# Turning the decayed keys of a gated linear attention by a transposing DMA in place of TensorE

### What is the reference?

```python
def gla(q, k, v, log_a):
    ...
    bcum = jnp.cumsum(la, axis=2)
    b_last = bcum[:, :, -1]
    q_dec = qf * jnp.exp(bcum)
    k_inv = kf * jnp.exp(-bcum)
    k_end = kf * jnp.exp(b_last[:, :, None] - bcum)
    ...
    att = jnp.einsum('bnthk,bnshk->bnhts', q_dec, k_inv)
    att = jnp.where(mask, att, 0.0)
    o_intra = jnp.einsum('bnhts,bnshv->bnthv', att, vf)

    def step(state, xs):
        qd, ke, vc, bl = xs
        o = jnp.einsum('bthk,bhkv->bthv', qd, state)
        state = jnp.exp(bl)[..., None] * state + jnp.einsum('bshk,bshv->bhkv', ke, vc)
        return state, o
```

### What was edited?

SyncE issues one transposing DMA for each unit, from `kiT` to `kit`, once VectorE has written `kiT` and the unit before the last has been read by `U`. `T` and the copy are gone. `A` waits for the keys themselves and for bank 3 (its last reader is VectorE's masking of the scores), `U` waits for the DMA, and VectorE, before it writes `kiT` again, waits for the DMA that read it. SyncE's first three loads of the output projection that follows GLA move to after the eighth unit's transpose. `kit` is aligned to 32 bytes.

```diff
--- before.py
+++ after.py
@@ -174,6 +174,7 @@
         self.dec = [cv([4], F32) for _ in range(3)]
         self.qdT = [cv([512], BF16) for _ in range(2)]
         self.kiT = [cv([512], BF16) for _ in range(2)]
+        self.ar_off += -self.ar_off % 8
         self.kit = [cv([4, 128], BF16) for _ in range(2)]
         self.gv = [cv([4, 256], BF16) for _ in range(2)]
         self.attm = [cv([4, 128], BF16) for _ in range(2)]
@@ -266,7 +267,7 @@
         s.a_sp = sem("act_sp"); s.d_B = sem("dve_cumsum"); s.a_Ei = sem("act_Ei"); s.a_Ed = sem("act_Ed")
         s.q_dec = sem("pool_dec"); s.p_gv = sem("pe_gv"); s.a_gv = sem("act_gv")
         s.p_k = sem("pe_k"); s.d_k = sem("dve_ki"); s.p_q = sem("pe_q"); s.d_q = sem("dve_qd")
-        s.p_kt = sem("pe_kt"); s.a_kt = sem("act_kt")
+        s.kt = [sem("kit_dma%d" % i) for i in range(2)]
         s.p_A = sem("pe_att"); s.d_att = sem("dve_att"); s.p_U = sem("pe_U"); s.d_S = sem("dve_state")
         s.q_S = sem("pool_state16"); s.p_O = sem("pe_glaO")
         s.a_osq = sem("act_osq"); s.p_N = sem("pe_norm"); s.a_nl = sem("act_norm_ln"); s.a_rsb = sem("act_rsb")
@@ -382,6 +383,8 @@
         e.dma_start(out=self.gB, in_=bass.AP(sg.tensor, sg.offset, [[0, 128], [1, D]])).then_inc(s.gBl, 16)
         for l in range(2):
             for b in range(NSEQ):
+                if l == 1:
+                    self.sp_gla(e, b)
                 self.sp_out(e, l, b, 0)
                 if l == 0:
                     self.sp_out(e, l, b, 1)
@@ -453,8 +456,9 @@
         if F is not None:
             for i in range(NF):
                 self.sp_front(e, F, i)
-        for m in range(3):
-            self.sp_load(e, l, b, h, m)
+        if (l, h) != (1, 0):
+            for m in range(3):
+                self.sp_load(e, l, b, h, m)
         for m in range(NT):
             e.wait_ge(s.d_om, 32 * O + 2 * m + 2)
             sem, _ = self.stored(O, m)
@@ -463,6 +467,21 @@
                 self.sp_load(e, l, b, h, m + 3)
             if F is not None and m >= 1 and m + 7 < NT:
                 self.sp_front(e, F, m + 7)
+
+    def kit_turned(self, g):
+
+        return self.s.kt[g % 2], 16 * (g // 2 + 1)
+
+    def sp_gla(self, e, b):
+        s = self.s
+        for g in range(16 * b, 16 * b + 16):
+            e.wait_ge(s.d_k, g + 1)
+            if g >= 2:
+                e.wait_ge(s.p_U, 2 * (g - 1))
+            e.dma_start_transpose(out=self.kit[g % 2], in_=self.kiT[g % 2]).then_inc(s.kt[g % 2], 16)
+            if g % 16 == 7:
+                for m in range(3):
+                    self.sp_load(e, 1, b, 0, m)
 
     def sp_last(self, e, b):
         s = self.s
@@ -1090,21 +1109,12 @@
                 e.wait_ge(s.d_q, rg)
             self.pe_proj(e, banks[4], w[:, :, 0:128], tg).then_inc(s.p_q, 1)
 
-        def T(r):
-            rg = 16 * b + r
-            pb = banks[3][:, :].bitcast(BF16)
-            e.wait_ge(s.d_k, rg + 1)
-            if rg >= 1:
-                e.wait_ge(s.d_att, rg)
-            for i in range(4):
-                mm = e.transpose(pb[:, i * 128:(i + 1) * 128], self.kiT[rg % 2][:, i * 128:(i + 1) * 128],
-                                 self.ident_b[:, :])
-            mm.then_inc(s.p_kt, 1)
-
         def A(j):
             jg = 16 * b + j
-            e.wait_ge(s.a_kt, jg + 1)
+            e.wait_ge(s.d_k, jg + 1)
             e.wait_ge(s.d_q, jg + 1)
+            if jg >= 1:
+                e.wait_ge(s.d_att, jg)
             for i in range(4):
                 c = slice(i * 128, (i + 1) * 128)
                 mm = e.matmul(banks[3][:, c], self.kiT[jg % 2][:, c], self.qdT[jg % 2][:, c], start=True, stop=True)
@@ -1113,6 +1123,8 @@
         def U(j, pair):
             jg = 16 * b + j
             e.wait_ge(s.a_gv, 2 * jg + pair + 1)
+            if pair == 0:
+                e.wait_ge(*self.kit_turned(jg))
             if jg > 0 or pair > 0:
                 e.wait_ge(s.d_S, 4 * jg + 2 * pair)
             for n in range(2):
@@ -1176,7 +1188,6 @@
                 O(j)
             if 0 <= j + 1 < 16:
                 v(j + 1, 1)
-                T(j + 1)
             if j >= 0:
                 gate(j, 0)
                 norm(j)
@@ -1538,11 +1549,6 @@
             if 0 <= j + 1 < 16:
                 rg = jg + 1
                 gv(j + 1, 1)
-                e.wait_ge(s.p_kt, rg + 1)
-                if rg >= 2:
-                    e.wait_ge(s.p_U, 2 * (rg - 1))
-                e.activation(self.kit[rg % 2].rearrange("p a b -> p (a b)"), banks[3][:, :].bitcast(BF16)[:, 0:512], AF.Copy
-                             ).then_inc(s.a_kt, 1)
             if j + 2 < 16:
                 rg = jg + 2
                 e.wait_ge(s.d_B, rg + 1)
@@ -1865,6 +1871,7 @@
                 e.wait_ge(s.a_Ei, rg + 1)
                 if rg >= 2:
                     e.wait_ge(s.p_A, rg - 1)
+                    e.wait_ge(*self.kit_turned(rg - 2))
                 e.tensor_tensor(self.kiT[rg % 2], banks[1][:, :], self.Ei[rg % 2], op=ALU.mult).then_inc(s.d_k, 1)
                 e.wait_ge(s.p_q, rg + 1)
                 e.wait_ge(s.a_Ed, rg + 1)
```

### What did one profiled run look like?

The page is one execution under the profiler, slowest core; times in us unless marked ns, Lnnn a source line. Parts: engine busy times, 40 slices in busy tenths (PEclk is TensorE's granted clock), DMA queues, the critical chain, the costliest instruction groups (busy, mean ns, idle before and its releaser), DMA issues.

```text
span 2561.2 us, 47531 instructions; the slowest of 8 cores (2528.6 to 2561.2 us)
## 1 busy us (share of the span) xinstructions
PE 2294.4 (90%) x15530; PEld 1298.0 (51%) x15792; DVE 1524.1 (60%) x1681; ACT 1171.8 (46%) x2155; POOL 960.9 (38%) x714
## 2 busy tenths in 40 slices
PE   3799999899999989999897999767999889899977
PEld 1244844344484435655355666523555446566643
DVE  1874622577362164554286989736454438789866
ACT  3630421433041335674065666544666316566643
POOL 2310023310003322333066878721233208678850
PEclk8799999999999999999998999979999999999999
DMA  9466160884906292310857867576131266876765
GB/s 186 103 125 197 67 156 17 263 181 67 257 17 155 36 301 58 59 26 20 252 97 128 139 114 116 104 213 230 26 59 26 60 212 118 143 120 124 112 143 199
DMA packets 351323, 321.99 MB, mean 126 GB/s; under 512 B 290528, under 2 KB 290656, under 8 KB 351088
## 3 DMA queue, kind: packets, MB, share of 16 engines
q1 hardware_dynamic: 329600, 240.78, 36.7%
q0 software_dynamic: 21488, 78.16, 18.8%
HBM read 258.63 MB, written 67.11 MB: 127 GB/s over the span
## 4 chain that ended last, share of the span: by engine, by line
PE 66%; DMA 17%; ACT 7%; issue 5%; DVE 3%; POOL 1%; SPq 1%; ACTq 0%; DVEq 0%; POOLq 0%
PE bank L836 20%; PE bank L1234 12%; DMA xs_scratch<-arena 7%; PE bank L1010 7%; PE bank L1220 5%; PE bank L1070 4%; PE bank L1251 4%; PE bank L930 4%; PE bank L1268 3%; DMA arena<-xs_scratch 2%; DMA arena<-arena 2%; DMA wr<-ada_w 2%; DMA arena<-x 1%; PE bank L1057 1%; DMA wr<-pool_waT 1%
## 5 line engine op out<-in xcount | busy, mean ns | idle before, releaser
L1897 DVE TENSOR_TENSOR_SCAN arena<-arena,bank 128x2048 f32<-128x2048 f32 (+15 forms) x256 | 603.0, 2405 | 128.5 <-ACT arena L1582 128.5
L710 POOL TENSOR_TENSOR arena<-arena 128x2176 bf16<-128x2176 f32 x128 | 487.9, 3812 | 314.9 <-DVE arena L1897 292.1
L836 PE MATMUL bank<-hT,wr 128*128 128x512 bf16 x2476 | 575.9, 384 | 12.5 <-ACT hT L1389 4.5
L1010 PE MATMUL bank<-yT,ow 128*128 128x512 bf16 x2004 | 465.5, 387 | 26.2 <-DVE arena L1789 23.5
L1582 ACT ACTIVATE arena<-bank 128x512 f32<-128x512 f32 (+3 forms) x640 | 336.9, 538 | 241.0 <-PE bank L1251 139.8
L836 PEld LDWEIGHTS bank<-hT,wr 128*128 128x128 bf16 x2560 | 251.2, 99 | 300.8 <-issue 21.1
L1234 PE MATMUL bank<-hT,wr 128*128 128x512 bf16 x1474 | 385.6, 384 | 7.8 <-ACT tt L1610 4.3
L1789 DVE SCALAR_TENSOR_TENSOR arena<-bank,abT,arena 128x512 f32<-128x512 f32 x256 | 184.9, 747 | 287.8 <-PE bank L1010 134.3
L1010 PEld LDWEIGHTS bank<-yT,ow 128*128 128x128 bf16 x2048 | 202.1, 100 | 282.3 <-issue 57.7
L1234 PEld LDWEIGHTS bank<-hT,wr 128*128 128x128 bf16 x1536 | 146.1, 99 | 161.0 <-issue 12.8
L1251 PE MATMUL bank<-arena 128*128 128x512 bf16 (+3 forms) x592 | 202.7, 348 | 23.2 <-ACT arena L1574 12.3
(11 more groups left out here) (147 smaller groups left out, 2815.8 us busy)
## 6 DMA issues: line engine op xcount, KB each, us to landing
arena<-xs_scratch SPq DMA_DIRECT2D x128, 512.0 KB, 6.6
xs_scratch<-arena SPq DMA_DIRECT2D x96, 512.0 KB, 6.8
wr<-odd_in_w POOLq DMA_DIRECT2D x56, 512.0 KB, 8.8
arena<-x SPq DMA_DIRECT2D x51, 512.0 KB, 7.4
wr<-even_in_w POOLq DMA_DIRECT2D x32, 512.0 KB, 9.7
out<-arena SPq DMA_DIRECT2D x32, 512.0 KB, 4.7
wr<-ada_w POOLq DMA_DIRECT2D x24, 512.0 KB, 14.7
ow<-even_out_w POOLq DMA_DIRECT2D x8, 1024.0 KB, 27.0
```

What stands on the lines that cost most here:

```text
L710: e.tensor_tensor(self.w[m % 3], self.P[m % NP][:, 1:PW + 1], self.P[m % NP][:, 0:PW], op=ALU.subtract).then_inc(s.q_w, 1)
L836: mm = e.matmul(pb[:, :], w[:, kc, :], self.hT[:, kc, tg * 512:(tg + 1) * 512], start=(kc == 0), stop=(kc == 7))
L1010: mm = e.matmul(self.banks[obanks[n % nb]][:, :], self.ow[:, j, c * 128:(c + 1) * 128], self.yT[:, j, tg * 512:(tg + 1) * 512], start=(j = ...
L1897: e.tensor_tensor_scan(row, row, bass.AP(one.tensor, one.offset, [[512, 128], [0, hi - lo]]), 1.0, op0=ALU.mult, op1=ALU.mult).then_inc(s. ...
```

### How long did it take before?

| | before |
|---|---|
| median of 3 runs | 2586.93 us (2553.07 to 2597.92) |
| profiled execution, span of the slowest core | 2561.2 us |
| spans of the 8 cores in it | 2528.6 to 2561.2 us |
| TensorE matmul busy | 2294.4 us (90%) |
| VectorE busy | 1524.1 us (60%) |
| ScalarE busy | 1171.8 us (46%) |
| GpSimd busy | 960.9 us (38%) |
| chain that ended last: TensorE, DMA, ScalarE | 66%, 17%, 7% |

### Did it help?

The kernel now needs 0.51% more time.

The change makes the kernel slower by half a per cent: the ratio of its time to that of the kernel before is 1.0051, with a 95% interval of 1.0031 to 1.0071, which is 13 us. The median of all its 20 runs is 2570.29 us (2559.08 to 2860.75), that of 20 runs of the kernel before 2593.67 us (2550.24 to 2921.67). The two medians stand the other way round because some executions of either kernel, more of the one before, fell in a disturbed state of the chip; the ratio leaves those out. The profiled executions show no difference in span (2557.7 us after, 2561.2 us before), since the work ahead of GLA, which the change does not touch, was 8 us shorter in that execution of after (956.9 us up to the first `la` matmul, median of the cores, against 965.2). So the place has to be looked for by stage.

What follows compares the result with a forecast made beforehand. TensorE was taken to bound the gated linear attention stage. From 2586.93 us it took 7 for the removed transposes and added 0 to 2 for delayed turns, giving 2580 us, range 2549 to 2599 us.

Steps and rivals of the forecast that it cites:

- 7 us less: GLA stage, both sequences: removing transposes and copy gains 0.23 us a unit, about 7 us over 32 units.
- What bounds the stage, and what the removal gives: GLA units: TensorE sets the pace, busy 54.51 of 56 us; a unit gains 0.23 us, not 0.82.
- How long a turn takes alone: Transposing DMA of 128x512 elements in each GLA unit: estimated 2 to 4 us to landing, hidden.
- 0 to 5 us in all: GLA stage: bursts of weight loads beside the transposing DMA may delay a few turns, costing this much in total.
- a window of 7.4 us: Each GLA unit after the change: time from VectorE's key product to the state matmul; 7.6 us before.
- the rival of the prediction: GLA: DMAs land at 9.7 us, stopping TensorE 2.3 us a unit, 74 us, about 2653 us; over 2% slower given 0.07.

### Why was the prediction wrong?

It forecast 7 us less, and the kernel became 13 us slower. The median of 2570.29 us lies in its range of 2549 to 2599 us all the same; that is the width of the range, which came from the spread of three times, and no merit of the mechanism.

In what follows a unit is one head and 512 tokens of GLA, 16 a sequence; a turn is the transposing DMA of a unit's keys; and a calm unit is one whose turn nothing waited for.

**What bounds the stage, and what the removal gives.** The prediction said that TensorE sets the pace, and that of the four transposes (0.23 us) and the copy (0.59 us) only the first counts, 0.23 us a unit, since ScalarE's other work is released by TensorE's gate matmuls. This held: a calm unit went from 14.05 to 13.83 us in the mean of all cores, and TensorE's idle time before the small gate matmul stayed, at 0.22 us after 0.28. With the weight loads held back so that no turn was late, the two stages fell from 234.2 and 234.0 us to 229.0 and 231.4 us, 7.8 us in all, and the kernel was 0.36% faster than before (0.13 to 0.58%). The forecast 7 us are there, with a little luck: 5.6 us of the 7.8 lie between the first and the last norm matmul of the stages, and the rest in their beginnings, which differ by some 3 us between the cores of one kernel.

**How long a turn takes alone.** The prediction estimated 2 to 4 us from the larger transposing DMAs of the next stage, 4.5 us for 128x2176 elements. It is 2.5 us with the DMA engines free, in a window of 7.2 us from its issue to the state matmul that reads it. This held too.

**What the weight loads beside it cost: the step that failed.** The prediction put "0 to 5 us in all" on a few turns that the weight loads delay, and its sum took only 0 to 2 of them. Measured, the late turns cost 17.4 us: the two stages are 239.7 and 238.1 us with them, and 229.0 and 231.4 us with the loads held back. The main cause of the slower kernel is this: in two units of each sequence a turn lands after 8 to 13 us instead of 2.5, since GpSimd's burst of weight loads is on the same DMA engines. On the profiled core the turn of unit 6 was issued at 1054.16 us, while two loads of 1024 KB and the last of three of 512 KB were still moving; it landed after 10.94 us, 0.3 us behind the last load, and held TensorE for 3.84 us. With these loads cut to one eighth, and the turns untouched, no turn took over 5.5 us on any core, units 1 and 6 of the first sequence went from 18.37 and 20.61 us to 13.75 and 13.81, and the kernel was 0.41% faster than before instead of 0.51% slower. With all bytes kept and the loads only held back until a turn had landed it was 0.36% faster. The bursts stood in the trace of the kernel before: its weight loads for this layer have 8.8 us (512 KB) and 19.3 us (1024 KB) to landing. These were the numbers to put beside a window of 7.4 us, and not the 4.5 us of a turn in a stage with other traffic. The prediction did name turns that wait behind weight loads, but only as a rival in which all 32 units lose 2.3 us; it happened in 4 units of the 32.

Why a turn is hit so hard the trace shows in part. 32 turns added 347008 - 329600 = 17408 packets to SyncE's queue, all of them under 512 B, so 544 for a turn. The loads beside it have 976 packets for 3.67 MB, 3.8 KB each. Of the 544 packets of unit 6's turn one had moved 3.8 us behind its issue, where a calm turn has moved all of its own after 2.5 us; then 244 moved from 1058 to 1063 us while the loads moved 256; and the last 299 moved from 1063 us on, when the loads had 50 left. So the late turn begins late, then moves about one small packet for each large one, and lands only when the burst has ended: all 32 late turns of the 8 cores landed 0.26 to 0.45 us behind the last load of their burst. Why it begins late no run shows, and none varied the size of the packets. The Trainium skill, DMA: Bandwidth & Descriptors, under "Queues, rings and completion order", says that an engine takes turns between the queues at the grain of a packet, and under "Issuing engines are not separate DMA queues" that transfers issued by different engines run on the same 16 DMA engines and interleave. The trace agrees with the second: a turn issued by SyncE lands after 10.9 us beside loads issued by GpSimd, and after 2.5 us without them. The like counts of 244 and 256 agree with the first; the packets it speaks of hold several descriptors each, and no row shows whether those of the trace do.

**What a wait costs: left out.** Even the rival of the prediction, late turns at 2.3 us a unit, priced the idle time alone. In unit 6 on the profiled core, behind the idle 3.84 us, TensorE's granted clock was 0.51 for 7 us, and its next matmuls took 3.59 us instead of 1.91 and 2.07 instead of 1.09; unit 6 lost 6.8 us against a calm one, of which 3.84 were the wait and 3.0 the clock. The clock's share differs: it was 1.6 us behind a wait of 2.97, 1.5 behind one of 4.02, and nothing behind one of 1.54. When TensorE was given 16 matmuls without use to do ahead of the wait, the turn stayed late and the clock stayed at 1.00 on that core; on all 8 cores it fell behind one such wait, where it had fallen at 28 of 32 before.

**The sum.** On the profiled core 0 the first stage is 6.3 us longer: units 1 and 6 add 10.9 us, and the other units and the stage's beginning give back 4.6. Over the 8 cores the two stages add 9.6 us, which is within the 8 to 18 us of the ratio's interval. A rival is that the change also moves SyncE's first three loads of the output projection to after the eighth turn. No run moved them back alone. But both kernels with harmless weight loads, cut or held back, keep these three loads where the change put them, and are 0.41 and 0.36% faster than before, 10 and 9 us, of which their GLA stages give 8.5 and 7.8. That leaves no cost to see for the moved loads.

### What carries over to other kernels?

A DMA put in place of engine work is to be priced by its landing time under the traffic of its own stage, at the worst moment, and compared with the window there; a median from another stage says little. Where large transfers can fall into its window, hold them back until it has landed: here that took no bytes away, and turned +0.5% into -0.4%. And a wait of some us on TensorE is to be counted with what the clock takes behind it, which here was 1.5 to 3.0 us for waits of 3 to 4 us on the profiled core.

### What did the runs show of the hardware?

- A transposing DMA of 128x512 bf16 elements within the on-chip memory lands after 2.5 us when the engines are free, occupies SyncE's queue for 1.19 us, and consists of 544 packets under 512 B. Beside the bursts of weight loads (212 GB/s on the profiled core) it took 8.1 to 13.3 us in all 32 cases on the 8 cores, and landed 0.26 to 0.45 us behind the last load of the burst.
- On every core a turn issued 0.65 us ahead of a burst of loads landed after 4.3 to 6.0 us and made nothing wait, and one issued 0.6 to 0.8 us behind the first load of another burst took 10.1 to 13.3 us. The two bursts are not alike (five loads and three), so that the order alone decides is not shown.
- On the profiled core TensorE's granted clock fell from 1.00 to 0.51 after 3.84 us without work and was back at 1.00 some 7 us behind the end of the wait. It did not fall when the wait was filled down to 0.59 us, nor behind a wait of 1.54 us. It fell at 28 of the 32 waits of 1.04 to 6.31 us on the 8 cores.
